# Another order of scores, turns and values on TensorE in an attention stage

### What is the reference?

```python
def causal_dense_attention(q, k, v, scale):
    ...
    def one_block(args):
        qi, i = args
        s = jnp.einsum('bqhd,bkhd->bhqk', qi, k).astype(jnp.float32) * scale
        qpos = i * Q_BLOCK + jnp.arange(Q_BLOCK)
        mask = kpos[None, :] <= qpos[:, None]
        s = jnp.where(mask, s, NEG_INF)
        p = jax.nn.softmax(s, axis=-1).astype(v.dtype)
        return jnp.einsum('bhqk,bkhd->bqhd', p, v)
...
        o_mla = causal_dense_attention(q_mla, k_mla, v_mla, (MLA_NOPE + MLA_ROPE) ** -0.5)
...
        o_dil = dilated_attention(qd, kd, vd)
...
        mix = jnp.concatenate([o_mla.reshape(B, S, MLA_HEADS * MLA_V),
                               o_dil.reshape(B, S, DIL_WIDTH)], axis=-1) @ w_o[l]
```

### Which lines change?

TensorE does the same groups of instructions in each step in another order. Before, each step was scores, values, turn. Now an even step is scores, turn, values, and an odd step is values, turn, scores. So values of two steps in a row stand side by side, and so do scores. No other engine's program changes.

```diff
             for t in range(NS + 4):
-                if t < NS:
+                if t < NS and t % 2 == 0:
                     scores(t)
-                if t >= 4:
+                if t >= 4 and t % 2:
                     values(t - 4)
                 if 3 <= t < NS + 3:
                     turn(t - 3)
+                if t >= 4 and t % 2 == 0:
+                    values(t - 4)
+                if t < NS and t % 2:
+                    scores(t)
```

### What did one profiled run look like?

One profiled execution on the slowest core, in us unless ns is written; L12 is line 12 of the kernel. 1 busy time (PEld: TensorE's weight loads), 2 busy tenths in 40 slices (PEclk: granted clock), 3 DMA queues, 4 the chain that ended last, 5 costly groups with the idle time before them and its releaser, 6 DMA issues.

```text
span 1808.3 us, 30662 instructions
## 1 busy us (share of the span) xinstructions
PE 1751.9 (97%) x11893; PEld 1558.8 (86%) x11893; DVE 1081.6 (60%) x1726; ACT 747.3 (41%) x1103; POOL 312.8 (17%) x314
## 2 busy tenths in 40 slices
PE   5999999999999999899999999999999999999997
PEld 4776766788888888899999999999999899989986
DVE  6655586776773679647754473343754666654643
ACT  4467574455331333533222354435522544332322
POOL 2012295211000005240023223220101000000002
PEclk8999999999999999999999999999999999999999
DMA  9453532343333232454424642223443233333332
GB/s 312 120 128 94 166 107 82 113 109 100 95 93 104 83 98 88 114 145 133 125 75 110 186 140 81 85 78 118 138 140 94 70 93 94 93 94 94 93 91 73
DMA packets 321159, 201.06 MB, mean 111 GB/s; under 512 B 51279, under 2 KB 303814, under 8 KB 320918
## 3 DMA queue, kind: packets, MB, share of 16 engines
q1 hardware_dynamic: 305584, 161.45, 31.7%
q0 software_dynamic: 7952, 24.83, 4.5%
q10 hardware_dynamic: 7510, 13.22, 2.0%
HBM read 177.75 MB, written 17.24 MB: 108 GB/s over the span
## 4 chain that ended last, share of the span: by engine, by line
PE 89%; DVE 5%; ACT 4%; issue 1%; DMA 1%; POOL 0%; SPq 0%; DVEq 0%; ACTq 0%; POOLq 0%
PE ps L1437 68%; PE ps L1958 3%; PE ps L1578 1%; PE ps L1736 1%; PE ps L1942 1%; PE ps L1746 1%; PE ps L1938 1%; PE ps L1762 1%; PE ps L1635 1%; PE ps L2026 1%; PE ps L1926 1%; DVE wlo L2106 1%; PE ps L1650 1%; PE ps L2046 1%; PE ps L1554 1%
## 5 line engine op out<-in xcount | busy, mean ns | idle before, releaser
L1437 PE MATMUL ps<-zhi,whi 128*128 128x258 f32 (+2 forms) x2072 | 643.5, 311 | 1.6 <-ACT ub L1193 1.0
L1437 PE MATMUL ps<-zlo,whi 128*128 128x258 f32 (+2 forms) x2072 | 637.1, 307 | 0.0
L1437 PE MATMUL ps<-zhi,wlo 128*128 128x258 f32 (+2 forms) x2072 | 635.7, 307 | 0.0
L1437 PEld LDWEIGHTS ps<-zhi,whi 128*128 128x128 f32 x2072 | 394.8, 191 | 24.4 <-issue 2.2
L2106 DVE TENSOR_TENSOR wlo<-stage,whi 128x1024 fp32r<-128x1024 f32 x256 | 326.0, 1275 | 149.9 <-ACT whi L904 138.1
L1437 PEld LDWEIGHTS ps<-zlo,whi 128*128 128x128 f32 x2072 | 394.0, 190 | 19.9 <-issue 1.2
L1437 PEld LDWEIGHTS ps<-zhi,wlo 128*128 128x128 f32 x2072 | 394.4, 190 | 17.9
L904 ACT ACTIVATE whi<-stage 128x1024 fp32r<-128x1024 f32 x256 | 269.4, 1055 | 307.8 <-PE ps L1437 261.1
L1437 PE MATMUL ps<-ghi,whi 128*128 128x512 f32 x340 | 134.8, 397 | 0.0
L1437 PE MATMUL ps<-glo,whi 128*128 128x512 f32 x340 | 134.4, 395 | 0.0
L1437 PE MATMUL ps<-ghi,wlo 128*128 128x512 f32 x340 | 134.1, 395 | 0.0
(11 more groups left out here) (425 smaller groups left out, 2965.8 us busy)
## 6 DMA issues: line engine op xcount, KB each, us to landing
stage<-in_w_up_dram SPq DMA_DIRECT2D x88, 512.0 KB, 3.8
stage<-in_w_in_dram SPq DMA_DIRECT2D x74, 512.0 KB, 4.0
stage<-in_w_down_dram SPq DMA_DIRECT2D x32, 512.0 KB, 3.9
ring<-in_w_ada_dram POOLq DMA_DIRECT2D x24, 512.0 KB, 4.5
adab<-in_w_ada_dram SPq DMA_DIRECT2D x16, 512.0 KB, 8.1
stage<-in_w_down_dram SPq DMA_DIRECT2D x16, 384.0 KB, 3.4
stage<-in_w_o_dram SPq DMA_DIRECT2D x8, 512.0 KB, 3.9
ring<-in_w_ada_dram SPq DMA_DIRECT2D x8, 512.0 KB, 4.2
```

The lines of the kernel that those rows point to most:

```text
L1437: last = pe.matmul(out, w(a, k), x(k, t0, t1), start=(k == 0 and a is whi and x is x_hi), stop=(k == ks - 1 and a is wlo))
```

### How fast was the old version?

| | |
|---|---|
| time, median of 3 runs | 1808.93 us (1808.38 to 1814.03) |
| the profiled execution's span | 1808.3 us |
| TensorE busy, whole span | 1751.9 us, 97% |
| VectorE, ScalarE, GpSimd busy, whole span | 60%, 41%, 17% |
| 216 to 300 us (attention): TensorE busy | 76.73 of 84 us |
| there: VectorE, ScalarE, GpSimd busy | 64.19, 55.69, 72.75 us |
| GpSimd, one round of four steps, dilated half | 9.20 us of work, 0.58 us idle |
| GpSimd, one round of four steps, dense half | 9.42 us of work, 0.60 us idle |
| granted TensorE clock in the attention | 0.98 of full |

### Did it help?

The kernel now needs 1.2% more time.

The changed kernel takes 1832.82 us (median of 4 executions, 1826.44 to 1838.62) against 1809.66 us (4 executions, 1808.38 to 1814.03) for the kernel before: ratio 1.0124, 95% interval 1.0100 to 1.0147. That is 23 us more, where 11 us were forecast.

A forecast was written before the change was run, and what follows sets the result against it. GpSimd's loop through the reciprocal was taken to bound the attention stage; 7.2 us (second half's four rounds) + 3.6 us (three rounds of the first) + 0.5 us (first round) = 11.3 us, giving 1820 us, range 1813 to 1827 us.

The forecast's parts named there:

- The loop through the reciprocal: Attention stage: GpSimd's scaling, turn, widest scores, reciprocal; 9.5 of 10.02 us before, 11.7 us after, 1.7 us over.
- The size in the dense half: Second half of the attention stage: 1.8 us more in each of four rounds, 7.2 us.
- some waiting for the copies: Attention's second half: waits for copies behind the pulled-forward values, taking the loop's 1.7 us over to 1.8 us a round.
- The size in the dilated half: First half of the attention stage: 1.2 us for three rounds, 3.6 us, and about 0.5 us for the first round.
- The strongest counter-case: Attention: loop doesn't hold the stage; like groups side by side save 0.15 us at 32 joints; about 1804 us; faster 0.08.

### Why the prediction had the direction right and the size wrong

The prediction said that moving the widest scores behind a turn and values closes a loop through GpSimd: scaled probabilities of the two wide steps, the turn, then 2.20 us of values and turn that stood elsewhere before, the widest scores, their mask, and behind it the reciprocal that GpSimd waits for. The waits for copies entered its sum with about 0.1 us a round. (A turn is the transposes of one step's probabilities; scores are the products ahead of them, values the products behind.) It forecast 1820 us, 1813 to 1827 us. The kernel took 1832.82 us.

**The main cause is another wait, the copy of the turned tiles from PSUM to `PT`, as the trace records it on ScalarE.** That is the step that failed: the copies were put at nearly nothing. In a dense round (four steps) TensorE waited 0.59, 0.69 and 0.89 us for such copies, 2.17 us, where the round grew by 2.23 us (10.02 to 12.25 us) and had no such wait before. In a dilated round it waited 5.08 us, where it had waited 1.09 us; three of the four waits, 4.10 us, are recorded as for ScalarE's copy, and the fourth, 0.98 us, recorded as for GpSimd, ended 0.15 us behind such a copy. That round grew by 5.19 us (9.78 to 14.97 us), and most of what the waits leave is groups of TensorE that ran at the lower clock.

The order makes these waits in two ways. An odd step now turns a tile ahead of its scores, but ScalarE's program still takes an exponential of those scores ahead of the copy of that tile; so a tile that is ready lies in PSUM until scores that come later are computed, masked and exponentiated, and the next turn, which writes the same PSUM banks, waits (0.59 us). And an even step turns a tile that the odd step behind it multiplies at once. Scores stood between a turn and its values before; now one group of values does, 0.44 us ahead of the second wait, while the copy stands behind ScalarE's exponentials and its copy of outputs (0.69 and 0.89 us). Ahead of the last of these VectorE was late as well, with a sum of 1.28 us in front of the mask.

The runs bear it out. With TensorE's changed order untouched, but every copy of a turned tile first on ScalarE and VectorE, and the split of weights and the copy of outputs behind it, the dense round fell to 11.22 us and the attention from 111.9 to 97.7 us. Attention took 83.9 us before, so that edit gave back about half of the loss there. With the reciprocal early as well it took 91.8 us, 20 of the 28 us given back. These lengths are each of one profiled execution, and that of the changed kernel was the slowest of four. The kernel's times say it more weakly: 1826.28 us with the copies first, ratio to before 1.0098 (1.0080 to 1.0116), whose interval overlaps that of the change, 1.0124 (1.0100 to 1.0147); with both edits 1822.05 us, 1.0060 (1.0035 to 1.0086), which lies clear of it.

The Trainium skill, page "PSUM — Partial Sum Buffer", section "Engine vs sequencer instructions", says that the queues of ScalarE, VectorE and GpSimd are strictly first in, first out. The trace agrees: a tile turned by 292.33 us was copied only at 294.68 us, behind an exponential that ScalarE could begin no earlier than 293.96 us.

Point by point:

- *The loop through the reciprocal.* It exists, but it isn't what held the changed kernel. With the reciprocal of the third step of a round put ahead of the masks of the fourth the dense round stayed at 12.25 us, and the kernel took 1833.99 us. With the copies first the loop did hold the round, at 11.22 us, and there the same edit gave 0.35 us a round (11.22 to 10.87 us). So the forecast direction rests on something real. The predicted loop was 11.7 us, 0.5 us too long: it took 3.32 us from the start of the widest scores to GpSimd's next work, and 2.79 us came. In the kernel before a part of that path was VectorE at a sum for another part of the kernel, so with 2.79 us in its place the loop had, by this estimate, about 1 us of slack and not 0.5 us. In a dense round before, the first head's widest scores were done by 268.44 us, but VectorE was at that sum and their mask began at 269.42 us:

```profile
268.22 1.28 DVE L2279 SCALAR_TENSOR_TENSOR asum<-ring,csil,asum 128x1024 f32<-128x1024 f32 x1
269.42 0.68 DVE L2394 CUSTOM_DVE_ANT_0 pb<-ps,cst 128x512 f32<-128x512 f32 x1
```

- *The size in the dense half.* 1.8 us a round were forecast, 2.23 us came. Near, but by luck: the sum allowed "some waiting for the copies" as a fringe of 0.1 us, and TensorE's recorded waits, 2.17 us, were all for copies.
- *The size in the dilated half.* This is where most of the forecast's error lies: 1.2 us a round for three rounds and 0.5 us for the first, 4.1 us in all, and in the profiled execution 16.7 us came, with 5.19 us in the round that was read. The other four rounds were put at 7.2 us, and 11.3 us came. The prediction moved work along TensorE's program only, and didn't ask for each other engine which of its instructions now wait for something later than before. There ScalarE also splits weights (1.04 us) and copies outputs (0.58 us) in front of a copy that TensorE needs.
- *The clock.* No term stood for it. After the gaps TensorE ran at 1.2 GHz in stretches, and the granted clock was 0.76 of full from 240 to 280 us, for 1.00 before. With products put into the gaps it was 1.00, and the attention was 5.8 us shorter, which is an estimate of what the clock cost in that execution; the kernel as a whole was not faster. The Trainium skill, page "TensorE: Matmul & The Clock Gate", section "What's actually happening", tells of two levels, 1.2 and 2.4 GHz, and says that recent activity of the engine chooses between them. The trace agrees: 0.76 with TensorE waiting, 1.00 with products in the gaps.
- *The saving where scores stand beside scores and values beside values.* The strongest counter-case priced it at 0.15 us a joint, 0.6 us in a round of four steps. A saving is there, but under the waits. The round of 10.87 us (copies first and reciprocal early) less TensorE's waits of 0.47 and 0.64 us leaves 9.76 us; the round of 11.78 us (copies first in odd steps) less its waits of 1.52 and 0.52 us leaves 9.74 us. Before, with no such wait, the round was 10.02 us. By this estimate TensorE's own work fell by nearly 0.3 us a round, about half of the price. TensorE wasn't the limit any more, so nothing of it reached the time.
- *Which half of the change costs.* With even steps changed alone (scores, turn, values) and odd steps as before, the kernel took 1810.74 us, ratio 1.0000 (0.9977 to 1.0023). The loss belongs to odd steps that begin with values and end with scores, together with what the even steps leave ready for them.

What stays open: whether the last 0.85 us of the dense round would go with the waits that are left with all edits in place, 0.47 us for a copy and 0.64 us for GpSimd, as no run took them away; and why filling the gaps shortened the attention and not the kernel.

### What carries over to other kernels?

Where engines run fixed programs against each other, moving a group of instructions on one of them must be checked against the order of every other: for each instruction there, look whether what it waits for now comes later than what stands behind it. Look too at what stands between a group and the one that uses its result: it is what hides the copy between them. A short copy that another engine needs at once should stand ahead of work that waits for something farther back; and a wait that ends last on one engine (GpSimd's for the reciprocal here) may only say that it is starved, so look at the waits of the engine that was busiest before.

### What was not expected of the hardware?

The granted clock fell in the dilated half, where TensorE's waits were up to 1.7 us, and not in the dense half, where they were 0.6 to 0.9 us (1.00 from 280 to 320 us). With the copies first and the outputs and splits behind them it was 1.00 from 224 to 300 us. Executions of the same changed kernel had mean clocks from 0.979 to 0.986, and the one with the lowest was the slowest (1838.62 us), the one with the highest the fastest (1826.44 us).
